# Gated recurrence: the next head's decayed keys made at the sixth level and turned ahead of the head's output, the queries' part made behind the third level

## Chip, cores and metric

One core of one Trainium2 chip. The metric is the device time of one execution in microseconds (us); the kernel before takes 3052.68 us, the median of 3 runs (3050.23 to 3058.72).

## What is computed

Two blocks, each of two layers, on 512 tokens of width 1024. The change touches the first block only: four heads of a gated linear recurrence, beside an attention in three branches. Cut to the recurrence, with 128 channels of keys and of values in a head:

```
def hgrn2_chunkwise(q, log_f, k, v):
    """S_t = diag(f_t) S_{t-1} + k_t v_t^T (k = 1 - f), o_t = S_t^T q_t. q,log_f,k [B,H,T,DK], v [B,H,T,DV]."""
    ...
        b = jnp.cumsum(lfi.astype(jnp.float32), axis=-2)
        diff = b[..., :, None, :] - b[..., None, :, :]
        decay = jnp.exp(jnp.where(causal, diff, -jnp.inf))
        A = jnp.einsum('bhtd,bhsd,bhtsd->bhts', qi, ki, decay)
        o = jnp.einsum('bhts,bhsv->bhtv', A, vi) + jnp.einsum('bhtd,bhdv->bhtv', qi * jnp.exp(b), S)
        b_last = b[..., -1:, :]
        S_new = jnp.exp(b_last[..., 0, :])[..., None] * S + jnp.einsum(
            'bhsd,bhsv->bhdv', ki * jnp.exp(b_last - b), vi)
...
        o_hg = hgrn2_chunkwise(heads(hq, HG_HEADS), log_f, k_hg, heads(hi, HG_HEADS))
        o_hg = rmsnorm(o_hg, hgrn_onorm_g[i]).transpose(0, 2, 1, 3).reshape(B, T, HG_W)
        y_hg = o_hg * jax.nn.sigmoid(hgo) * jax.nn.silu(hz)
```

## The kernel before

**Work and engines.** The kernel is written by hand for each engine: one list of steps, made by `steps_one` for a layer of the first block and `steps_two` for one of the second, is walked by TensorE (PE), ScalarE (ACT) and VectorE (DVE), each of which issues its own part of every step in that order; each runs its own instructions in order and waits at semaphores. A loop runs the first list twice (two layers), then the second list twice.

**The chunks of weights.** The large products are cut into chunks of weights, `tm` steps: `("tm", kind, i, n, ...)` is part i of n of the product `kind`. A chunk of 512 columns is 24 matmuls (4 tiles of tokens, 2 tiles of depth, and 3 products: both operands are split in a high and a low part, `whi`, `wlo`, `xhi`, `xlo`). SyncE (SP) loads a chunk into one of four places of `raw`; ScalarE makes the high part (L2008), GpSimd (POOL) the low part (L2679), three chunks ahead of the product. ScalarE's cast stands at the head of its part of a `tm` step and waits until PE has begun that chunk (`chunk_begun`). On the last chunk of a product ScalarE takes the four tiles out of PSUM: for `go` with three functions each (L1194, L1196, L1197), for `nq` with two scalings and a square (L1209, L1210), which VectorE then sums (L1464).

**The recurrence.** A head's 512 tokens are four chunks of 128. Inside a chunk the matrix A is built in seven levels, where level lv pairs blocks of 64 >> lv tokens, and the diagonal as an eighth. For each level VectorE makes differences of the running log decay `bT` (`level_logs`, L1508 and L1509), ScalarE their exponential (`level_decay`, L1232), VectorE multiplies queries and keys by it (L1535, L1536), PE multiplies the two (L890), and VectorE keeps the valid part of the result in `At` (`keep`, L1514, two levels later; those of the last three come in `step_hg_kv`). Levels alternate between two halves of `dE`, `Ql` and `Kl`. The steps of head h are:

- `hg_prep`: ScalarE makes exp(b) in `eB` (L1237), the decay of keys to their chunk's end in `kdx` (four instructions, L1240) and that of whole chunks in `ebl` (L1241); VectorE makes `qdec` (L1521) and `kdec` (L1522), the decayed queries and keys; PE turns `kdec` (L761, the group "kd"), ScalarE copies it to `kdt` (L1122).
- `hg_level` 0 to 7; `hg_kv`: PE's products of turned keys and values (L903), VectorE's states `S` (L1546 to L1554) with the last three `keep`s.
- `hg_out`: PE's output `o` from `At` and from `qdec` with `S` (L916, L918); then ScalarE's squares (L1254), VectorE's sum, ScalarE's root, and VectorE's scaling and product with the gate (L1563 to L1572).

`hg_turn` comes later. For head 2 the four `z_gate` steps stand among the levels: three functions of ScalarE (L1096, L1079, L1080) and three products of VectorE (L1487, L1488, L1491).

**What sets the order.** `merged_in` spreads the recurrence's steps evenly among the chunks `go` to `kw`. ScalarE and VectorE walk `followed(steps1)`: where the last chunk of a product is followed by `hg_level` or `hg_prep`, these two engines take that step first and the chunk's PSUM tiles after. PE walks the list as it is.

**PSUM.** Groups of the recurrence take banks 4 to 7 in turn, in the order of the list; a group waits until the one before it on its bank was read.

In the texts below "level 6 of head 0" means that `hg_level` step, and go.3, z.1, nq.3, ks.1, kw.1 mean part 3, 1, 3, 1, 1 of those products (go, z and nq have 512 columns, ks 256, kw 280).

Of the kernel before, what the change touches and what calls it, by code (L numbers as in the profile page):

```python
# [28 lines left out]
ALU = mybir.AluOpType  # L29
ACT = mybir.ActivationFunctionType  # L30
AX = mybir.AxisListType.X

P = 128
# [3 lines left out]
TT = T // P  # L37
# [6 lines left out]
HG = 4  # L44
# [214 lines left out]
def steps_one():  # L259
# [3 lines left out]
    side = []  # L263
    for h in range(HG):
        side += [("hg_prep", h)]
        for lv in range(LEVELS + 1):
            side += [("hg_level", h, lv)] + ([("z_gate", lv // 2)] if h == HG - 2 and lv % 2 else [])
        side += [("hg_kv", h), ("hg_out", h)]
# [197 lines left out]
def build(nc, d, out, counts):  # L466
# [3 lines left out]
    with ExitStack() as ctx:  # L470
# [10 lines left out]
        h = sb("h", [P, TT, D])  # L481
# [42 lines left out]
        qT = sb("qT", [P, HG, T], where=one)  # L524
# [5 lines left out]
        eB, kdx, qdec, kdec = (decays[:, i, :] for i in range(4))  # L530
# [3 lines left out]
        ebl = sb("ebl", [P, TT], where=one)  # L534
# [193 lines left out]
        b_ready = signal("b_ready")[0]  # L728
        go_ready = signal("go_ready")[0]
        d_ready, e_ready, qk_ready = signal("d_ready")[0], signal("e_ready")[0], signal("qk_ready")[0]  # L730
        prep_exp, prep_done = signal("prep_exp")[0], signal("prep_done")[0]
        q_ready, k_ready, qr_ready, kc_ready = (signal(n)[0] for n in ("q_ready", "k_ready", "qr_ready", "kc_ready"))
        cin_ready, clo_ready = signal("cin_ready")[0], signal("clo_ready")[0]
# [15 lines left out]
        def tensor_one(pe, l):  # L749
# [157 lines left out]
            def step_hg_out(step):  # L907
                hh = step[1]
                name = ("o", hh)
                pe.wait_ge(*G.evacuated(("kv", hh), l))  # L910
                for lv in range(LEVELS - 2, LEVELS + 1):
                    pe.wait_ge(*G.evacuated(("A", hh, lv), l))
                pe.wait_ge(*G.free(name, l))
                for c in range(TT):
                    o = G.ps(name)[:, c * P:(c + 1) * P]
                    mm = pe.matmul(o, At[:, hh % 2, c, :], v[:, c, hh * P:(hh + 1) * P], start=True, stop=(c == 0))  # L916
                    if c:
                        mm = pe.matmul(o, qdec[:, c * P:(c + 1) * P], S[:, c - 1, :], start=False, stop=True)  # L918
                mm.then_inc(*G.full(name))
# [144 lines left out]
        def scalar_one(act, l):  # L1064
# [168 lines left out]

            def step_hg_prep(step):
                hh = step[1]
                act.wait_ge(*b_ready.at(l, hh + 1))
                nc.scalar.activation(eB[:, :], bT[:, hh, :], ACT.Exp)  # L1237
                for c in range(TT):
                    at = slice(c * P, (c + 1) * P)
                    nc.scalar.activation(kdx[:, at], bT[:, hh, at], ACT.Exp, scale=-1.0, bias=bT[:, hh, (c + 1) * P - 1:(c + 1) * P])  # L1240
                nc.scalar.activation(ebl[:, :], bT[:, hh, P - 1::P], ACT.Exp).then_inc(*prep_exp.up())  # L1241
                level_decay(hh, 0)
                copy_group(kdt[:, :, :].rearrange("p c d -> p (c d)"), ("kd", hh))
# [105 lines left out]
            def step_y_part(step):  # L1349
                qt, g = step[1:]  # L1350
                if g == NKV - 1:
# [5 lines left out]
                     "forget_early": step_forget_early, "forget_late": step_forget_late, "tm": step_tm, "p_turn": step_p_turn, "hg_prep": step_hg_prep,  # L1357
# [11 lines left out]
        def vector_one(dve, l):  # L1369
# [147 lines left out]
            def step_hg_prep(step):  # L1517
                hh = step[1]
                level_logs(hh, 0)
                dve.wait_ge(*prep_exp.at(l, hh + 1))  # L1520
                tt_(qdec[:, :], qT[:, hh, :], eB[:, :], ALU.mult)  # L1521
                tt_(kdec[:, :], kT[:, hh, :], kdx[:, :], ALU.mult).then_inc(*prep_done.up())  # L1522

# [198 lines left out]
            def step_y_part(step):  # L1722
# [6 lines left out]
                if g == NKV - 1:  # L1729
                    dve.wait_ge(*hi_s.next(l))  # L1730
                    tt_(xlo[:, HG:KD, at], by_head(y[qt % 2]), xhi[:, HG:KD, at].bitcast(F32), ALU.subtract).then_inc(*y_done.up())
                    if qt == TT - 1:
# [4 lines left out]
                     "forget_early": step_forget_early, "forget_late": step_forget_late, "tm": step_tm, "p_turn": step_p_turn, "hg_prep": step_hg_prep,  # L1737
# [1100 lines left out]
```

## Time and profile before

| | |
|---|---|
| median of 3 runs | 3052.68 us (3050.23 to 3058.72) |
| the profiled execution, and its span from first to last instruction | 3055.16 us; 3053.2 us |
| granted TensorE clock, mean over the span | 0.958 |
| busy: PE, PE's weight loads, VectorE, ScalarE, GpSimd | 92%, 77%, 40%, 42%, 38% |
| stretch from the recurrence's first head to its last, layer one (88 to 260 us) | 172 us: PE busy 143.57, clock 0.91 |
| the same stretch of layer two (630.5 to 802.5 us) | 172 us: PE busy 143.67, clock 0.91 |

Busy shares are means over the whole program. How long a step takes is read from the stretch in which it stands: there the idle time of PE counts, with what ended it, and the granted clock of PE behind it.

### The profile page before, as it was taken

To read this page: it belongs to the slowest core of one execution; us is meant where nothing else is said; L and a number is where in the kernel's file an instruction comes from. 1 tells how busy PE (TensorE), PEld (TensorE's weight loads), DVE (VectorE), ACT (ScalarE), POOL (GpSimd) and SP (SyncE) were. 2 spreads that over 40 slices of the span, in tenths; PEclk is the share of its full clock that TensorE was granted. 3 is DMA by queue.
4 is the path that set the end of the run, shared out by engine and by line. 5 is a ranking of instruction groups with operands and counts; after the bars stand their busy time and mean duration, and the time that the engine had idled before them with its cause. 6 is when DMAs were issued, how large, how long until landed. Compare 5 with 4: busy or idle time off the path is not lost.

```text
span 3053.2 us, 40445 instructions
## 1 busy us (share of the span) xinstructions
PE 2816.1 (92%) x13636; PEld 2338.1 (77%) x13636; DVE 1222.2 (40%) x2186; ACT 1286.9 (42%) x2191; POOL 1154.3 (38%) x537
## 2 busy tenths in 40 slices
PE   8978789998878999899998999999899999899998
PEld 6768658777766787688786887878778787787887
DVE  4755762375666233443323331313442422232132
ACT  5443654554365352444343442324244443243242
POOL 3313343432234333244352444444234344244442
PEclk9989899999979999899999999999899999999999
DMA  5212103321210232133341233333122333133332
GB/s 147 63 43 70 35 1 90 93 68 42 61 49 1 70 113 76 55 95 98 92 124 48 84 98 95 97 93 112 56 83 84 103 104 103 51 95 97 90 97 97
DMA packets 269779, 242.33 MB, mean 79 GB/s; under 512 B 29377, under 2 KB 201601, under 8 KB 269569
## 3 DMA queue, kind: packets, MB, share of 16 engines
q1 hardware_dynamic: 266672, 235.12, 26.3%
q10 hardware_dynamic: 2896, 4.52, 0.5%
q8 instruction: 118, 1.93, 0.3%
q14 instruction: 93, 0.75, 0.1%
HBM read 237.51 MB, written 2.10 MB: 78 GB/s over the span
## 4 chain that ended last, share of the span: by engine, by line
issue 47%; PE 25%; POOL 25%; DVE 1%; ACT 1%; POOLq 0%; DVEq 0%; ACTq 0%
POOL wlo L2679 23%; PE bank L1867 4%; PE bank L1870 4%; PE bank L1871 4%; PE bank L1806 3%; PE bank L1805 3%; PE bank L1802 3%; PE bank L1757 0%; PE bank L1989 0%; POOL Ql L2671 0%; POOL dE L2671 0%; PE bank L1036 0%; POOL Kl L2671 0%; POOLq L2678 0%; POOL vv L2671 0%
## 5 line engine op out<-in xcount | busy, mean ns | idle before, releaser
L2679 POOL TENSOR_TENSOR wlo<-raw,whi 128x1024 fp32r<-128x1024 f32 (+2 forms) x440 | 1058.5, 2411 | 1709.0 <-ACT whi L2008 1708.8
L2008 ACT CAST whi<-raw 128x1024 fp32r<-128x1024 f32 (+2 forms) x443 | 456.4, 1034 | 738.0 <-PE bank L1867 493.2
L1802 PE MATMUL bank<-xhi,whi 128*128 128x512 f32 x928 | 365.1, 393 | 0.2 <-issue 0.2
L1806 PE MATMUL bank<-xhi,wlo 128*128 128x512 f32 x928 | 363.3, 392 | 0.0
L1805 PE MATMUL bank<-xlo,whi 128*128 128x512 f32 x928 | 363.0, 391 | 0.0
L1867 PE MATMUL bank<-whi,xhi 128*128 128x512 f32 x832 | 331.3, 398 | 12.2 <-DVE xlo L2262 6.5
L1870 PE MATMUL bank<-wlo,xhi 128*128 128x512 f32 x832 | 328.0, 394 | 0.0
L1871 PE MATMUL bank<-whi,xlo 128*128 128x512 f32 x832 | 327.9, 394 | 0.0
L775 PE MATMUL bank<-whi,xhi 128*128 128x512 f32 (+2 forms) x704 | 263.6, 374 | 3.1 <-DVE pT L1391 3.1
L778 PE MATMUL bank<-wlo,xhi 128*128 128x512 f32 (+2 forms) x704 | 257.8, 366 | 0.0
L779 PE MATMUL bank<-whi,xlo 128*128 128x512 f32 (+2 forms) x704 | 257.2, 365 | 0.0
L1802 PEld LDWEIGHTS bank<-xhi,whi 128*128 128x128 f32 x928 | 175.5, 189 | 38.0 <-issue 1.4
L1806 PEld LDWEIGHTS bank<-xhi,wlo 128*128 128x128 f32 x928 | 175.3, 189 | 37.0
L1805 PEld LDWEIGHTS bank<-xlo,whi 128*128 128x128 f32 x928 | 175.5, 189 | 36.1
L1867 PEld LDWEIGHTS bank<-whi,xhi 128*128 128x128 f32 x832 | 158.9, 191 | 46.9 <-issue 7.4
L1871 PEld LDWEIGHTS bank<-whi,xlo 128*128 128x128 f32 x832 | 158.7, 191 | 34.0
L1870 PEld LDWEIGHTS bank<-wlo,xhi 128*128 128x128 f32 x832 | 159.2, 191 | 32.5
L775 PEld LDWEIGHTS bank<-whi,xhi 128*128 128x128 f32 x704 | 136.4, 194 | 24.8 <-DVE pT L1391 3.6
L779 PEld LDWEIGHTS bank<-whi,xlo 128*128 128x128 f32 x704 | 135.2, 192 | 21.0
L778 PEld LDWEIGHTS bank<-wlo,xhi 128*128 128x128 f32 x704 | 136.1, 193 | 19.5
L2371 DVE TENSOR_TENSOR h<-h,bank 128x512 f32<-128x512 f32 x64 | 44.0, 687 | 264.9 <-PE bank L1871 264.9
L1867 PE MATMUL bank<-whi,gT 128*128 128x512 f32 x352 | 139.0, 395 | 9.3 <-DVE gT L2366 9.3
(492 smaller groups left out, 5006.2 us busy)
## 6 DMA issues: line engine op xcount, KB each, us to landing
raw<-in_w_in SPq DMA_DIRECT2D x147, 512.0 KB, 3.7
raw<-in_w SPq DMA_DIRECT2D x132, 512.0 KB, 3.8
raw<-in_w_pg SPq DMA_DIRECT2D x16, 512.0 KB, 3.8
raw<-in_w_o SPq DMA_DIRECT2D x16, 512.0 KB, 3.8
raw<-in_xa_k SPq DMA_DIRECT2D x16, 512.0 KB, 4.0
raw<-in_xa_v SPq DMA_DIRECT2D x16, 512.0 KB, 4.2
raw<-in_xa_q SPq DMA_DIRECT2D x16, 512.0 KB, 3.9
raw<-in_xa_o SPq DMA_DIRECT2D x16, 512.0 KB, 3.8
```

What stands on the lines that cost most here:

```text
L775: mm = pe.matmul(o, a, wh, start=(i == 0 and kk_ == 0), stop=False)
L778: pe.matmul(o, a, wl, start=False, stop=False)
L779: mm = pe.matmul(o, b, wh, start=False, stop=(i == n - 1 and kk_ == nk - 1))
L1802: mm = pe.matmul(o, wh, rhs[0][:, k, :], start=(k == 0), stop=False)
L1805: pe.matmul(o, wh, rhs[1][:, k, :], start=False, stop=False)
L1806: mm = pe.matmul(o, wl, rhs[0][:, k, :], start=False, stop=(k == KD - 1))
L1867: mm = pe.matmul(G.ps(name)[:, :], a, wh, start=(i == 0 and kk_ == 0), stop=False)
L1870: pe.matmul(G.ps(name)[:, :], a, wl, start=False, stop=False)
L1871: mm = pe.matmul(G.ps(name)[:, :], b, wh, start=False, stop=(i == n - 1 and kk_ == nk - 1))
L2008: nc.scalar.copy(whi[:, j % SLOTS, 0:nk * cols], raw[:, j % SLOTS, 0:nk * cols]).then_inc(hi_split, 1)
L2371: tt_(at, at, G.ps(name)[:, :], ALU.add).then_inc(*G.empty(name))
L2679: nc.gpsimd.tensor_tensor(wlo[:, s, 0:n], raw[:, s, 0:n], whi[:, s, 0:n].bitcast(F32), ALU.subtract).then_inc(lo_split, 1)
```

## The change

The step `hg_prep` is divided in three. `hg_key` (ScalarE's four `kdx`, VectorE's `kdec`) of the next head now stands behind level 5, the sixth, of the head before; `hg_query` (ScalarE's `eB` and `ebl`, VectorE's `qdec`) stands behind level 2, the third, of its own head; what is left of `hg_prep` (the logs and the exponential of level 0, PE's turn of `kdec`, ScalarE's copy) stands between `hg_kv` and `hg_out` of the head before. Three semaphores take the place of one: `key_exp`, `query_exp` and `query_done`; PE's `hg_out` now waits for `query_done` too. The steps are one or two more for each head, so `merged_in` also puts them differently among the chunks. The new table entries of the three walks are left out here.

```diff
--- before.py
+++ after.py
@@ -261,11 +261,15 @@
             + tm("nq", "w_in", 2560, 512)
             + tm("ks", "w_in", 3328, 256) + tm("kw", "w_in", 3584, 280))
     side = []
+    side += [("hg_key", 0), ("hg_prep", 0)]
     for h in range(HG):
-        side += [("hg_prep", h)]
         for lv in range(LEVELS + 1):
             side += [("hg_level", h, lv)] + ([("z_gate", lv // 2)] if h == HG - 2 and lv % 2 else [])
-        side += [("hg_kv", h), ("hg_out", h)]
+            if lv == 2:
+                side += [("hg_query", h)]
+            if lv == 5 and h + 1 < HG:
+                side += [("hg_key", h + 1)]
+        side += [("hg_kv", h)] + ([("hg_prep", h + 1)] if h + 1 < HG else []) + [("hg_out", h)]
     hq = fm("hq", "w_in", 0, HG)
     low = [("fm_low", *x) for x in hq[:3]]
     s = low[:2] + [("turn_high", "mix")] + low[2:] + hq[:3] + [("sums", "mix")] + hq[3:] + [("rows", "mix")]
@@ -728,8 +732,9 @@
         b_ready = signal("b_ready")[0]
         go_ready = signal("go_ready")[0]
         d_ready, e_ready, qk_ready = signal("d_ready")[0], signal("e_ready")[0], signal("qk_ready")[0]
-        prep_exp, prep_done = signal("prep_exp")[0], signal("prep_done")[0]
+        key_exp, query_exp, prep_done = (signal(n)[0] for n in ("key_exp", "query_exp", "prep_done"))
         q_ready, k_ready, qr_ready, kc_ready = (signal(n)[0] for n in ("q_ready", "k_ready", "qr_ready", "kc_ready"))
+        query_done = signal("query_done")[0]
         cin_ready, clo_ready = signal("cin_ready")[0], signal("clo_ready")[0]
         cs_ready, ce_done, cp_ready = (signal(n)[0] for n in ("cs_ready", "ce_done", "cp_ready"))
         nm_ready = signal("nm_ready")
@@ -907,6 +912,7 @@
             def step_hg_out(step):
                 hh = step[1]
                 name = ("o", hh)
+                pe.wait_ge(*query_done.at(l, hh + 1))
                 pe.wait_ge(*G.evacuated(("kv", hh), l))
                 for lv in range(LEVELS - 2, LEVELS + 1):
                     pe.wait_ge(*G.evacuated(("A", hh, lv), l))
@@ -1231,14 +1237,23 @@
                 act.wait_ge(*d_ready.next(l))
                 nc.scalar.activation(dE[:, lv % 2, :], dE[:, lv % 2, :], ACT.Exp).then_inc(*e_ready.up())
 
+            def step_hg_key(step):
+                hh = step[1]
+                act.wait_ge(*b_ready.at(l, hh + 1))
+                if hh:
+                    act.wait_ge(*prep_done.at(l, hh))
+                for c in range(TT):
+                    at = slice(c * P, (c + 1) * P)
+                    ins = nc.scalar.activation(kdx[:, at], bT[:, hh, at], ACT.Exp, scale=-1.0, bias=bT[:, hh, (c + 1) * P - 1:(c + 1) * P])
+                ins.then_inc(*key_exp.up())
+
+            def step_hg_query(step):
+                hh = step[1]
+                nc.scalar.activation(eB[:, :], bT[:, hh, :], ACT.Exp)
+                nc.scalar.activation(ebl[:, :], bT[:, hh, P - 1::P], ACT.Exp).then_inc(*query_exp.up())
+
             def step_hg_prep(step):
                 hh = step[1]
-                act.wait_ge(*b_ready.at(l, hh + 1))
-                nc.scalar.activation(eB[:, :], bT[:, hh, :], ACT.Exp)
-                for c in range(TT):
-                    at = slice(c * P, (c + 1) * P)
-                    nc.scalar.activation(kdx[:, at], bT[:, hh, at], ACT.Exp, scale=-1.0, bias=bT[:, hh, (c + 1) * P - 1:(c + 1) * P])
-                nc.scalar.activation(ebl[:, :], bT[:, hh, P - 1::P], ACT.Exp).then_inc(*prep_exp.up())
                 level_decay(hh, 0)
                 copy_group(kdt[:, :, :].rearrange("p c d -> p (c d)"), ("kd", hh))
 
@@ -1517,9 +1532,18 @@
             def step_hg_prep(step):
                 hh = step[1]
                 level_logs(hh, 0)
-                dve.wait_ge(*prep_exp.at(l, hh + 1))
-                tt_(qdec[:, :], qT[:, hh, :], eB[:, :], ALU.mult)
+
+            def step_hg_key(step):
+                hh = step[1]
+                dve.wait_ge(*key_exp.at(l, hh + 1))
+                if hh:
+                    dve.wait_ge(*G.evacuated(("kd", hh - 1), l))
                 tt_(kdec[:, :], kT[:, hh, :], kdx[:, :], ALU.mult).then_inc(*prep_done.up())
+
+            def step_hg_query(step):
+                hh = step[1]
+                dve.wait_ge(*query_exp.at(l, hh + 1))
+                tt_(qdec[:, :], qT[:, hh, :], eB[:, :], ALU.mult).then_inc(*query_done.up())
 
             def step_hg_level(step):
                 hh, lv = step[1:]
```

Where the rows moved, at three places; names of lines differ by what the diff inserts (L1522 is now L1541, L1535 and L1536 are L1559 and L1560, L1508 and L1509 are L1523 and L1524, L1240 is L1247, L890 is L895, L761 is L766).

VectorE at head 0's levels 5 and 6, before (level 6 is the pair on 128x256):

```order
L1535 TENSOR_TENSOR Ql<-qT,dE 128x128x2 [waits e_ready]
L1536 TENSOR_TENSOR Kl<-kT,dE 128x128x2
L1514 COPY_PREDICATED At<-masks,bank 128x512
L1532 REGISTER_ALU [waits filled5]
L1533 REGISTER_ALU [waits emptied4]
L1535 TENSOR_TENSOR Ql<-qT,dE 128x256 [waits e_ready]
L1536 TENSOR_TENSOR Kl<-kT,dE 128x256
```

and with the change:

```order
L1559 TENSOR_TENSOR Ql<-qT,dE 128x128x2 [waits e_ready]
L1560 TENSOR_TENSOR Kl<-kT,dE 128x128x2
L1529 COPY_PREDICATED At<-masks,bank 128x512
L1541 TENSOR_TENSOR decays<-kT,decays 128x512 [waits emptied4,key_exp]
L1556 REGISTER_ALU [waits filled5]
L1557 REGISTER_ALU [waits emptied4]
L1559 TENSOR_TENSOR Ql<-qT,dE 128x256 [waits e_ready]
L1560 TENSOR_TENSOR Kl<-kT,dE 128x256
```

Head 1's `kdec`, with its wait for ScalarE's `key_exp`, now stands ahead of head 0's level 6; on ScalarE the `kdx` that it waits for stands behind the last tile of the product `go`:

```order
L1200 ACTIVATE ghg<-bank,minus 128x512 [waits filled3]
L1202 ACTIVATE ghg<-ghg 128x512 [waits emptied3]
L1080 REGISTER_ALU
L1203 ACTIVATE ghg<-ghg 128x512 [waits act_step]
L1247 ACTIVATE decays<-bT 128x128 [waits prep_done,b_ready]
L1247 ACTIVATE decays<-bT 128x128 x3
L2030 REGISTER_ALU
```

Before, the row behind the last L1197 of `go` was the cast of the next chunk.

PE behind head 0's output (its last products are L918, now L924), before:

```order
L916 MATMUL bank<-v,At 128x128
L918 MATMUL bank<-tB,decays 128x128
L877 REGISTER_ALU
L761 MATMUL bank<-ident,decays 128x128 [waits emptied7,prep_done]
L761 MATMUL bank<-ident,decays 128x128 x3
L754 REGISTER_ALU
L775 MATMUL bank<-whi,xhi 128x512 [waits lo_split]
```

and with the change:

```order
L922 MATMUL bank<-v,At 128x128
L924 MATMUL bank<-tB,decays 128x128
L889 REGISTER_ALU
L895 MATMUL bank<-Ql,Kl 128x128 [waits emptied4,qk_ready]
L895 MATMUL bank<-Ql,Kl 128x128 x3
L889 REGISTER_ALU
L895 MATMUL bank<-Ql,Kl 128x128 [waits emptied5,qk_ready]
L895 MATMUL bank<-Ql,Kl 128x128 x3
L759 REGISTER_ALU
L780 MATMUL bank<-whi,xhi 128x512 [waits lo_split]
```

The turn of head 1's keys is gone from here (it stands one chunk earlier, behind head 0's `hg_kv`); levels 0 and 1 of head 1 stand in its place, ahead of the chunk.

VectorE at head 2's levels 2 and 3 and the four sums of the product `nq`, before:

```order
L1535 TENSOR_TENSOR Ql<-qT,dE 128x32x8 [waits e_ready]
L1536 TENSOR_TENSOR Kl<-kT,dE 128x32x8
L1514 COPY_PREDICATED At<-masks,bank 128x512
L1463 REGISTER_ALU
L1464 TENSOR_REDUCE ssq<-sq 128x2x4 [waits emptied0]
```

and with the change:

```order
L1479 TENSOR_REDUCE ssq<-sq 128x2x4 [waits emptied3]
L1546 TENSOR_TENSOR decays<-qT,decays 128x512 [waits query_exp]
L1523 TENSOR_TENSOR dE<-bT 128x64x4 [waits qk_ready]
L1524 TENSOR_TENSOR dE<-bT 128x64x4
L1554 REGISTER_ALU
L1556 REGISTER_ALU [waits filled4]
L1557 REGISTER_ALU [waits emptied7]
L1559 TENSOR_TENSOR Ql<-qT,dE 128x32x8 [waits e_ready]
L1560 TENSOR_TENSOR Kl<-kT,dE 128x32x8
```

Level 3 of head 2 (the pair on 128x32x8) stood ahead of the sums; now it stands behind them and behind the new `qdec`. PE has this level right behind chunk nq.3 and level 2.

## Rows read from the trace of the kernel before

**Rows 1.** Who waited for whom, TensorE, whole trace: us, times, longest.

```profile
PE bank L761 <- DVE decays L1522: 23.7, 6, 5.8
...
PE bank L890 <- DVE Kl L1536: 17.3, 20, 4.3
PE bank L916 <- DVE At L1514: 15.5, 6, 3.0
```

**Rows 2.** Timeline of TensorE, layer one: start, us, line, operation, [idle before, releaser].

```profile
132.64 1.12 PE L761 MATMUL bank<-ident,decays 128*128 128x128 f32 x4 [5.69 <-DVE decays L1522]
...
168.37 1.22 PE L916 MATMUL bank<-v,At 128*128 128x128 f32 x4 [3.05 <-DVE At L1514]
...
202.60 4.02 PE L890 MATMUL bank<-Ql,Kl 128*128 128x128 f32 x16 [4.32 <-DVE Kl L1536]
...
220.75 0.71 PE L916 MATMUL bank<-v,At 128*128 128x128 f32 x4 [1.67 <-DVE At L1514]
...
228.35 1.11 PE L761 MATMUL bank<-ident,decays 128*128 128x128 f32 x4 [5.77 <-DVE decays L1522]
...
243.34 1.15 PE L890 MATMUL bank<-Ql,Kl 128*128 128x128 f32 x8 [0.80 <-DVE Kl L1536]
```

**Rows 3.** Busy time by stretch: length, PE, PEld, DVE, ACT, POOL, PE clock, DMA, GB/s.

```profile
119.89:125.23 5.34, 5.34 (x25) 4.35 (x24) 2.94 (x6) 3.02 (x5) 2.19 (x1) 1.00 0.01 3
132.64:140.50 7.86, 7.86 (x28) 6.51 (x29) 5.33 (x10) 3.21 (x5) 2.40 (x1) 0.74 0.13 33
168.37:178.35 9.98, 9.98 (x39) 8.43 (x39) 5.17 (x10) 4.11 (x11) 1.30 (x1) 0.70 0.10 29
202.60:210.70 8.10, 7.78 (x41) 7.42 (x41) 6.59 (x12) 3.07 (x5) 1.39 (x1) 0.64 0.05 6
220.75:222.58 1.83, 1.83 (x14) 1.64 (x14) 0.00 (x0) 0.00 (x0) 0.00 (x0) 1.00 1.06 202
```

**Rows 4.** Timeline, chunk go.3: ScalarE's first and last of 12, then TensorE behind it.

```profile
114.30 0.69 ACT L1194 ACTIVATE ghg<-bank,minus 128x512 f32<-128x512 f32 x1
...
121.39 0.63 ACT L1197 ACTIVATE ghg<-ghg 128x512 f32<-128x512 f32 x1
...
118.17 1.05 PE L890 MATMUL bank<-qT,kT 128*128 128x128 f32 x8
```

**Rows 5.** Timeline, the operations that move and one level's logs and products.

```profile
89.24 1.27 ACT L1240 ACTIVATE decays<-bT 128x128 f32<-128x128 f32 x4
...
131.91 0.68 DVE L1522 TENSOR_TENSOR decays<-kT,decays 128x512 f32<-128x512 f32 x1
132.51 0.42 DVE L1508 TENSOR_TENSOR dE<-bT 128x256 f32<-128x256 f32 x1
...
133.51 0.41 DVE L1536 TENSOR_TENSOR Kl<-kT,dE 128x256 f32<-128x256 f32 x1
```

**Rows 6.** Timeline, VectorE at the end of `hg_kv` begun and of `hg_out`, heads 1 and 0.

```profile
164.49 0.83 PE L903 MATMUL bank<-v,tC 128*128 128x128 f32 x6
...
165.57 0.71 DVE L1514 COPY_PREDICATED At<-masks,bank 128x512 f32<-128x512 uint8 x1
...
130.02 0.69 DVE L1572 TENSOR_TENSOR ghg<-ghg,tA 128x512 f32<-128x512 f32 x1
...
174.88 1.54 DVE L1572 TENSOR_TENSOR ghg<-ghg,tA 128x512 f32<-128x512 f32 x1
```

**Rows 7.** Timeline of ScalarE, head 2: gate 0, a level's exponential, first and last of nq.3.

```profile
182.18 0.62 ACT L1096 ACTIVATE et<-nzs 128x512 f32<-128x512 f32 x1
...
187.13 0.63 ACT L1232 ACTIVATE dE<-dE 128x512 f32<-128x512 f32 x1 [3.01 <-DVE dE L1509]
...
190.54 0.84 ACT L1209 ACTIVATE q<-bank,rstd 128x256 f32<-128x256 f32 x2 [0.32 <-PE bank L779]
...
195.35 0.69 ACT L1210 ACTIVATE sq<-bank,rstd 128x512 f32<-128x512 f32 x1
```

**Rows 8.** Timeline, GpSimd's part of a chunk beside two products of VectorE, head 3.

```profile
238.26 2.39 POOL L2679 TENSOR_TENSOR wlo<-raw,whi 128x1024 fp32r<-128x1024 f32 x1 [4.08 <-ACT whi L2008]
...
238.74 2.18 DVE L1535 TENSOR_TENSOR Ql<-qT,dE 128x256 f32<-128x256 f32 x1 [0.40 <-ACT dE L1232]
```

More of the change, by code:

```diff
@@ L1356, in scalar_one @@
                      "turn_low": step_turn_low, "turn_high": step_turn_high, "fm": step_fm,
-                     "forget_early": step_forget_early, "forget_late": step_forget_late, "tm": step_tm, "p_turn": step_p_turn, "hg_prep": step_hg_prep,
+                     "forget_early": step_forget_early, "forget_late": step_forget_late, "tm": step_tm, "p_turn": step_p_turn, "hg_key": step_hg_key, "hg_query": step_hg_query, "hg_prep": step_hg_prep,
                      "hg_level": step_hg_level, "hg_out": step_hg_out, "hg_turn": step_hg_turn,
@@ L1736, in vector_one @@
                      "turn_low": step_turn_low, "turn_high": step_turn_high, "rows": step_rows, "fm": step_fm,
-                     "forget_early": step_forget_early, "forget_late": step_forget_late, "tm": step_tm, "p_turn": step_p_turn, "hg_prep": step_hg_prep,
+                     "forget_early": step_forget_early, "forget_late": step_forget_late, "tm": step_tm, "p_turn": step_p_turn, "hg_key": step_hg_key, "hg_query": step_hg_query, "hg_prep": step_hg_prep,
                      "hg_level": step_hg_level, "hg_kv": step_hg_kv, "hg_out": step_hg_out, "hg_turn": step_hg_turn,
```

## Prediction

> **What bounds the kernel now.** Three views, in this order. The list of who waited for whom: in the recurrence TensorE (PE) waits for VectorE at three kinds of step, the turn of the decayed keys, the levels, and the output; over both layers 23.7, 17.3 and 15.5 us [rows 1], which is 28.3 us a layer. The timeline shows where, and the reader is to see that these are few and long: 5.69 us at head 1's turn, 3.05 at head 1's output, 4.32 at head 2's level 4, 1.67 at head 2's output, 5.77 at head 3's turn [rows 2]. The table of stretches gives what follows each: from the end of the wait the granted clock means 0.74, 0.70 and 0.64 of full speed over 8 to 10 us, so 7.86 x 0.26 = 2.0 us, 3.0 and 2.9 us are lost again, while behind the wait of 1.67 us it is 1.00 [rows 3]. In between PE is full, and it is the chain: what a step of PE gains or loses here the whole program gains or loses. So I count PE's waits and half-speed time, place by place, for one layer, and double it, since the totals of rows 1 are twice the single waits.
>
> **Prices.** A chunk of 512 columns is 5.34 us at full clock [rows 3]; one of 256 or 280 I estimate from it at 2.7 and 2.9. One level of PE is its eight matmuls, 0.9 (1.05 with the modelled end of the last [rows 4]). ScalarE's four key exponentials are 1.27 us, VectorE's product of keys 0.68, and a level's logs with its two products 1.4 (132.51 to 133.92) [rows 5]. Nothing is added or taken out of the work: same matmuls, exponentials and products, no DMA. Only order and waits count.
>
> **The change, place by place** (us a layer; + is slower).
>
> A. Head 0's start: one level fewer stands ahead of go.1, and keys no longer wait behind the logs. About -0.7.
>
> B. Chunk go.3. ScalarE's 12 functions on `go` run from 114.30 to 122.02, and PE ends that chunk at 118.17 [rows 4]: 3.85 us late. Today nothing that PE needs next stands behind them. With the change ScalarE makes head 1's key exponentials behind them (+1.27), VectorE its product of keys (+0.68) and only then head 0's level 6 (its two products, 0.7, half of the 1.4), for which PE waits right behind go.3. 3.85 + 1.27 + 0.68 + 0.7 and some 0.2 of handing over: a wait of 6.7 us that is not there today, and I take 2.0 of half speed behind it, as behind 5.69. +8.7. Queued behind VectorE's waiting instruction are level 6, its `keep` and all of `hg_kv`.
>
> C. Head 1's turn stands right behind `hg_kv` 0 and takes the bank of head 0's level 5, which VectorE reads only in `hg_kv`: at head 1 the products end at 165.32 and that `keep` at 166.28 [rows 6]. +1.0.
>
> D. Head 0's output. Today the turn behind it waits 5.69: 3.75 for the output's own steps (126.95 to 130.71 [rows 6]) and 1.95 for logs and two products. Now level 0 of head 1 stands behind it, and its logs of level 1 and products stand behind the same output steps on VectorE: 3.75 + 1.4, a wait of 5.2. -0.5, with the same 2.0 of half speed. So the first wait that the change is to remove stays.
>
> E. Head 1's output now has nq.1 between `hg_kv` and itself: the 3.05 goes, with 3.0 of half speed. -6.05.
>
> F. Chunk nq.3. The output's steps take 4.6 at head 1 (its last product 1.54 in place of 0.69 [rows 6]); with 1.4 each, levels 0 and 1 of head 2 come 6.2 and 7.6 us after the output's end, the second behind nq.2. Then PE runs nq.3 at once, to 13.9. ScalarE begins gate 0 at 7.4; from gate 0 to the end of level 3's exponential is 5.6 (182.18 to 187.76), and the four tiles of nq.3 are 5.5 (190.54 to 196.04) [rows 7]: 18.8. Then `eB` (0.63, the size of 187.13's), `qdec` 0.68 and logs with products of level 3, 1.4: 21.6. PE has done nq.3 and level 2 at 14.8 and waits 6.8. Level 4 follows 7.6 behind level 3, at 29.2, with a shorter wait than today's 4.32. Today it starts 31.2 us after head 1's output's end (171.4 to 202.60 [rows 2]), of which 7.6 are nq.1 and the turn, now ahead: 23.6. +5.6, in which the half speed is contained.
>
> G. Chunk ks.1. Gate 2 now stands behind this chunk's cast, and key 3 behind gate 2: cast until 1.2, gate 1.95, three products of VectorE 2.15, keys 0.68, level 6's products 0.7, together 6.7 against 2.7 (full) to 4.1 (half speed) for ks.1. +2.5, bounds +1 and +4.
>
> H. Head 2's output loses chunk ks.3 as cover: VectorE needs 3.05 behind `hg_kv` (head 1's wait), of which the turn of head 3's keys fills 0.66; 2.4 against 1.67 [rows 2]. +0.7.
>
> I. Behind it the wait of 5.77 and its 2.0 go. Level 0 of head 3 comes 6.0 after the output, kw.0 covers 2.9: a wait of 3.0, 1.0 more at levels 1 and 2, and between nothing and 2 of half speed, of which I take 0.7. -3.0.
>
> J. Query 3 between kw.1 and level 3. `qdec` falls on GpSimd's part of a chunk. Such a product of VectorE begun at 238.74 ended at 240.92, 0.27 after GpSimd's part (238.26 to 240.65), 2.18 in place of 0.42 [rows 8]. So `qdec` ends some 4.2 after kw.1's start, level 3's products at 5.65, kw.1 at 2.9: a wait of 2.7, 1.1 more at level 4, less today's 0.8 [rows 2] and some 0.5 at this place. +2.5.
>
> What rows 8 show is also a rule: the Trainium skill, "SBUF — State Buffer", section "Who interferes with whom", says that a VectorE instruction with two SBUF inputs and a GpSimd one that reads SBUF exclude each other for the whole instruction. The trace agrees (2.18 against 0.42); without that rule J would be 0.7, the sum below 8.95 a layer, and the time 3070.6.
>
> **The sum** is -0.7 + 8.7 + 1.0 - 0.5 - 6.05 + 5.6 + 2.5 + 0.7 - 3.0 + 2.5 = +10.75 a layer, +21.5 in two. The profiled execution's time, 3055.16, would become 3076.7; against the median of the three runs, 2.5 lower, it is 3052.7 + 21.5 = **3074.2**. Behind the recurrence the steps are the same and PE leads them all, so I let the delay through whole. Bounds: B without half speed 6.7, with 3.0 9.7; F within 2 either way; G 1 to 4; I -3.7 to -1.7; J 0 to 3. Not all fall to one side, so 5.5 to 14 a layer: 3064 to 3081.
>
> **Rivals.**
> 1. *ScalarE is ahead* (faster). If ScalarE stands earlier in its order than I have it at go.3, nq.3 and ks.1, B, F and G vanish and the wins E and I stay: 10.75 - 16.8 = -6.05 a layer, 3040.6. For it: in the stretch of z.0 ScalarE is busy for only 3.02 of 5.34 us [rows 3]. Against: at go.3 rows 4 show it without a gap, and the rows of the changed order put the key exponentials behind the twelfth function. It decides where the last key exponential ends 1.5 us before the chunk's last matmul in place of 5.1 after it; the sum turns when these three places together cost under 6.
> 2. *The waits only change places* (no change). Without half speed behind B (-2.0), F and G at their low ends (-2.0, -1.5), J without the hold of `qdec` (-1.8) and I at -3.7 (-0.7): 2.75 a layer, 3058.2. For it: D shows a wait that only moves, and 1.67 us left the clock at 1.00. Against: 3.05 us did not.
> 3. *More products are held* (slower still). At up to three more places on the path a moved product meets GpSimd's part and lasts 1.76 longer [rows 8]: +5.3 a layer, 3084.8. By the rule of "SBUF — State Buffer" in the Trainium skill each that meets it would. Against: at B and G GpSimd's part follows a cast that by then is over.
>
> **Chances.** The forecast 0.72, rival 1 0.08, rival 2 0.12, rival 3 0.08. The own range of the forecast is 3064 to 3081; to leave out no more than 2 in 10 I stretch it to rival 2 and rival 3 and the 3 us by which runs differ: 3057 to 3087. A measurement of this kernel can tell about 0.3%, 9.2 us, from no change: faster 0.08, same 0.12, slower 0.80.
>
> **What would show it.** Right: in the changed profile PE waits some 6.7 us at a level (L895) behind go.3, 5 us at L895 behind head 0's output, none at head 1's output, nearly 7 at head 2's level 3, and the turns (L766) wait 1 us or less. Total waits of PE at levels rise from 8.7 to 30 or more us a layer, those at turns fall from 11.9 to about 2, those at outputs to 4.5. Wrong: if the level behind go.3 starts without a wait, B and with it the sign of the sum falls; if the waits are there and the time is the same, half speed and the later steps take less than I let through.

## The result, and the profile after

The changed kernel takes 3082.06 us (median of 4 runs, 3075.2 to 3089.79) against 3051.65 for the kernel before (4 runs): ratio 1.0096, 95% interval 1.0066 to 1.0126. It is slower, as forecast (3074.2, range 3057 to 3087), by 30.4 us in place of 21.5.

Who waited for whom, TensorE, whole trace of the changed kernel (us, times, longest), beside [rows 1]:

```profile
PE bank L895 <- DVE Kl L1560: 64.7, 26, 6.5
...
PE bank L922 <- DVE At L1529: 8.8, 4, 3.0
...
PE bank L766 <- DVE At L1529: 4.1, 4, 1.0
```

Waits at turns for the decayed keys (23.7 us before) are gone (4.1 us for a bank stand in their place), those at outputs fell from 15.5 to 8.8, and those at levels rose from 17.3 to 64.7. The change removed what it was aimed at and paid for it at the levels. The timeline of TensorE, layer one, beside [rows 2], shows where:

```profile
122.83 2.07 PE L895 MATMUL bank<-Ql,Kl 128*128 128x128 f32 x8 [6.37 <-DVE Kl L1560]
133.63 0.66 PE L766 MATMUL bank<-ident,decays 128*128 128x128 f32 x4 [1.01 <-DVE At L1529]
146.72 3.67 PE L895 MATMUL bank<-Ql,Kl 128*128 128x128 f32 x16 [5.42 <-DVE Kl L1560]
...
201.88 2.07 PE L895 MATMUL bank<-Ql,Kl 128*128 128x128 f32 x8 [6.45 <-DVE Kl L1560]
210.45 1.15 PE L895 MATMUL bank<-Ql,Kl 128*128 128x128 f32 x8 [3.23 <-DVE Kl L1560]
212.40 2.07 PE L895 MATMUL bank<-Ql,Kl 128*128 128x128 f32 x8 [0.80 <-DVE Kl L1560]
...
220.95 1.30 PE L895 MATMUL bank<-Ql,Kl 128*128 128x128 f32 x8 [1.83 <-DVE Kl L1560]
231.93 0.66 PE L766 MATMUL bank<-ident,decays 128*128 128x128 f32 x4 [1.02 <-DVE At L1529]
233.96 0.71 PE L922 MATMUL bank<-v,At 128*128 128x128 f32 x4 [1.38 <-DVE At L1529]
241.99 3.33 PE L895 MATMUL bank<-Ql,Kl 128*128 128x128 f32 x15 [3.08 <-DVE Kl L1560]
252.26 2.95 PE L895 MATMUL bank<-Ql,Kl 128*128 128x128 f32 x11 [2.57 <-DVE Kl L1560]
...
269.46 1.12 PE L922 MATMUL bank<-v,At 128*128 128x128 f32 x4 [3.04 <-DVE At L1529]
```

In this order: level 6 of head 0 behind go.3 (place B), the turn of head 1 (C), level 0 of head 1 (D), level 3 of head 2 behind nq.3 and then level 4 (F), level 5 and, behind ks.1, level 6 (G), turn and output of head 2 (H), level 0 of head 3 (I), level 3 of head 3 behind query 3 (J), and head 3's output, which waited 3.05 before as well and began at 256.22: 13.24 earlier.

At go.3 the timeline of ScalarE and VectorE reads as the sum had it: the last function on `go`, the key exponentials behind it, the product of keys behind those, and level 6's products last.

```profile
119.50 0.63 ACT L1203 ACTIVATE ghg<-ghg 128x512 f32<-128x512 f32 x1
120.04 1.26 ACT L1247 ACTIVATE decays<-bT 128x128 f32<-128x128 f32 x4
121.33 0.69 DVE L1541 TENSOR_TENSOR decays<-kT,decays 128x512 f32<-128x512 f32 x1 [11.00 <-ACT decays L1247]
...
122.28 0.42 DVE L1560 TENSOR_TENSOR Kl<-kT,dE 128x256 f32<-128x256 f32 x1
```

VectorE sat idle for 11.00 us ahead of its product of keys, with level 6's exponential done since 108.70: a queue in order, with the wrong step at its head.

Busy time by stretch (columns as in [rows 3]; the granted clock stands behind GpSimd's): the recurrence of layer one, the stretches behind B, D and F's second wait, and the one behind G.

```profile
88.00:273.30 185.30, 146.39 (x833) 130.91 (x832) 98.38 (x198) 74.43 (x146) 40.44 (x20) 0.89 0.20 50
122.83:131.79 8.96, 8.96 (x41) 8.01 (x41) 0.50 (x1) 1.05 (x1) 2.40 (x1) 0.81 0.04 4
146.72:155.71 8.99, 8.99 (x41) 8.02 (x42) 6.38 (x14) 3.09 (x6) 2.41 (x1) 0.81 0.03 4
...
210.45:220.95 10.50, 7.87 (x41) 7.49 (x41) 6.03 (x13) 4.25 (x9) 1.38 (x1) 0.67 0.18 50
220.95:226.32 5.37, 5.37 (x32) 5.37 (x33) 1.74 (x3) 2.45 (x4) 1.38 (x1) 0.68 0.09 11
```

Behind B and D 1.7 us each are lost at half speed (8.96 x 0.19), near the 2.0 taken. The last row is what the sum did not have: behind a wait of only 1.83 us the clock means 0.68 for 5.37 us, another 1.7. In [rows 3] the clock is 1.00 behind a wait of 1.67, but that row covers only 1.83 us, up to the next wait.

### The profile page after: what moved, and what is told of

Same layout as the page of the kernel before. It is cut to its first block, busy times and chain, and to the rows that moved or that the text cites. A ratio compares the mean times of both kernels' runs of the same rounds, so it can differ in the third digit from the quotient of the medians.

```text
span 3073.3 us, 40455 instructions
## 1 busy us (share of the span) xinstructions
PE 2815.5 (92%) x13636; PEld 2342.2 (76%) x13636; DVE 1211.6 (39%) x2186; ACT 1286.2 (42%) x2191; POOL 1154.1 (38%) x537
## 4 chain that ended last, share of the span: by engine, by line
issue 47%; PE 25%; POOL 25%; DVE 1%; ACT 1%; POOLq 0%; DVEq 0%; ACTq 0%
POOL wlo L2703 23%; PE bank L1891 4%; PE bank L1895 4%; PE bank L1894 4%; PE bank L1830 3%; PE bank L1826 3%; PE bank L1829 3%; PE bank L1781 1%; PE bank L2013 0%; POOL dE L2695 0%; POOL Ql L2695 0%; PE bank L1042 0%; POOL Kl L2695 0%; POOLq L2702 0%; POOL vv L2695 0%
```

## The experiments

"Wait" is TensorE's in layer one; layer two repeats it where nothing else is said. All ratios are to the kernel before, with 95% intervals. Four of them (level 3 and query 3 moved, gate 2, head 0's output) have intervals that overlap that of the changed kernel; what these four show rests on their traces, not on their times. "A layer" is the time from head 0's first level to the start of head 3's output: 161.9 and 162.1 us before (layers one and two), 175.5 and 175.8 in the changed kernel.

**Key 1 ahead of the tiles of go** (place B). One word in `followed`:

```diff
-        if step[0] == "tm" and step[2] == step[3] - 1 and after[0] in ("hg_level", "hg_prep"):
+        if step[0] == "tm" and step[2] == step[3] - 1 and after[0] in ("hg_level", "hg_prep", "hg_key"):
```

> The changed kernel, but ScalarE makes head 1's key exponentials ahead of the four tiles of the product go (go.3) instead of behind them, and VectorE its product of keys with them; PE's order is the same. My theory (place B): the wait of 6.4 us at level 6 of head 0 is the product of keys standing behind the twelve functions on go; it falls to under 1 us, and with it the 1.8 of half speed, so 8 us a layer and about 16 in all: near 3066. Rival (level 6 waits for something else, such as its own logs or a bank): the wait stays above 5 us and the time at 3082. A third case: the wait goes, but PE meets the same delay at the banks of z.0 or at head 0's kv, because the tiles of go are read out 1.3 later; then less than half of the 16 us shows.

Measured: 3060.15 us, ratio 1.0023 (1.0011 to 1.0035). Level 6 starts without a wait, and the waits behind it stay as they were, but for level 6 of head 2 (3.12 in place of 1.83):

```profile
124.92 0.66 PE L766 MATMUL bank<-ident,decays 128*128 128x128 f32 x4 [1.01 <-DVE At L1529]
138.03 3.79 PE L895 MATMUL bank<-Ql,Kl 128*128 128x128 f32 x16 [5.41 <-DVE Kl L1560]
```

Head 3's output begins 7.90 us earlier than in the changed kernel (261.56 against 269.46), of which 0.5 was there at the first level; a layer is 7.4 and 8.8 us shorter. The theory holds: B is worth 8 us a layer, and its cause is the order of one step against four tiles. The medians differ by 22 us; the 6 beyond these 16 are less than the spread of the changed kernel's runs (3075.2 to 3089.79).

**Level 3 of head 2 ahead of the tiles of nq** (place F).

```diff
+        if step[:2] == ("tm", "nq") and step[2] == 3:
+            out[i:i + 4] = steps[i + 1:i + 4] + [step]
```

(steps i + 1 to i + 3 are level 2, query 2 and level 3.)

> The changed kernel, but ScalarE and VectorE take level 2, query 2 and level 3 of head 2 ahead of the four tiles of nq.3 instead of level 2 alone; PE's order is the same. My theory (place F): level 3's wait of 6.45 us falls to about 1, but the four tiles (5.5) and gate 1 (1.95) still stand ahead of level 4's exponential, so the wait at level 4 (3.2 today) rises to 5 or more; 2 to 4 us a layer are won, near 3075. Rival (the order at nq.3 alone is the cause): level 4 stays at 3.2 and all of F, 6 us a layer, comes back: near 3070. A third case: PE waits at the banks of ks.0 instead, since the tiles are read later; no gain.

Measured: 3076.39 us, ratio 1.0074 (1.0057 to 1.0090). Level 3's wait falls from 6.45 to 0.71, the four tiles of ks.0 each wait for a bank that is read later (0.59 and three times 0.33), and level 4 waits longer, as does level 6 (3.52 in place of 1.83):

```profile
197.09 1.15 PE L898 MATMUL bank<-Ql,Kl 128*128 128x128 f32 x8 [0.71 <-DVE Kl L1563]
198.83 0.39 PE L783 MATMUL bank<-whi,xhi 128*128 128x256 f32 x1 [0.59 <-ACT sq L1219]
...
208.84 4.00 PE L898 MATMUL bank<-Ql,Kl 128*128 128x128 f32 x16 [5.10 <-DVE Kl L1563]
```

Of F only about 2 us a layer come back by this order at head 2's output, and 1.4 and 1.1 at head 3's, less than the 2 to 4 expected. The tiles of `nq` and the gates still have to pass ScalarE and VectorE among head 2's levels; that they are the whole of the rest this run does not show.

**Query 3 ahead of level 2** (place J). Behind the list's end, for ScalarE and VectorE alone in effect, since PE has no part in the step:

```diff
+    i, j = s.index(("hg_level", 3, 2)), s.index(("hg_query", 3))
+    s.insert(i, s.pop(j))
```

> The changed kernel, but ScalarE and VectorE take query 3 ahead of level 2 of head 3 instead of behind it and behind kw.1's cast; PE's order is the same. My theory (place J): the decayed queries are held by GpSimd's part of the chunk behind kw.1's cast; made earlier they last 0.7 in place of over 2, the wait of 2.57 us at level 3 of head 3 falls under 1, level 2 gains 0.7 of waiting, and 2 to 3 us a layer are won: near 3077. Rival (level 3's wait is the levels' own chain, logs, exponential and products behind the cast): the wait stays at 2 or more and the time at 3082, or above by the 0.7 at level 2.

Measured: 3073.38 us, ratio 1.0059 (1.0037 to 1.0081). The wait of 2.57 at level 3 is gone, level 2 waits 0.68, and a layer is 3.4 and 4.0 us shorter. The timeline of the changed kernel (first two rows) and of this one (third) shows the product that moved:

```profile
247.86 2.37 POOL L2703 TENSOR_TENSOR wlo<-raw,whi 128x1024 fp32r<-128x1024 f32 x1 [7.82 <-ACT whi L2032]
...
248.45 2.34 DVE L1546 TENSOR_TENSOR decays<-qT,decays 128x512 f32<-128x512 f32 x1 [2.94 <-ACT ebl L1253]
```

```profile
245.26 0.69 DVE L1548 TENSOR_TENSOR decays<-qT,decays 128x512 f32<-128x512 f32 x1 [0.64 <-ACT ebl L1255]
```

The same product lasts 2.34 us where it begins 0.59 behind GpSimd's part and 0.69 where GpSimd is idle. The Trainium skill, "SBUF — State Buffer", section "Who interferes with whom", has the two exclude each other; the trace agrees.

**Gate 2 behind level 6 of head 2** (places G and H).

```diff
+    if ("z_gate", 2) in out:
+        out.remove(("z_gate", 2))
+        out.insert(out.index(("hg_level", 2, 6)) + 1, ("z_gate", 2))
     return out
```

> The changed kernel, but ScalarE and VectorE take gate 2 behind level 6 of head 2 instead of ahead of key 3; PE's order is the same. My theory (places G and H): the wait at level 6 of head 2 (1.83 us) falls under 0.7, and the half speed behind it goes too, the granted clock of the 5 us behind it rising from 0.68 to over 0.9, so 1.5 to 3 us a layer are won, near 3077. Rival (the half speed there stems from the longer waits at levels 3 and 4 ahead of it): the wait falls but the clock behind it stays under 0.75, and under 1.5 us a layer are won. A third case: gate 2 now stands ahead of level 7 and kv and delays the turn and output of head 2 by what it won.

Measured: 3075.25 us, ratio 1.0060 (1.0034 to 1.0085). Level 6 starts without a wait:

```profile
219.31 1.05 PE L898 MATMUL bank<-Ql,Kl 128*128 128x128 f32 x8
```

The clock of the 5 us from 217.50 on means 0.87 and behind 220.50 1.00, and head 3's turn begins at 228.69 where it began at 231.93, although this execution was 0.31 behind at level 3 (202.19 against 201.88): 3.5 us, 1.8 of wait and 1.7 of half speed. The gate's new place costs nothing at turn and output (1.02 and 1.38, as before). So gate 2 ahead of key 3 costs 3.5 where 2.5 was taken, and the half speed there was left out of the sum. The rival falls: the longer waits at levels 3 and 4 are still there (6.46 and 3.18), and the clock behind level 6 is 1.00.

**Head 0's output behind levels 0 and 1 of head 1** (place D), for ScalarE and VectorE.

```diff
+    if ("hg_out", 0) in out:
+        out.remove(("hg_out", 0))
+        out.insert(out.index(("hg_level", 1, 1)) + 1, ("hg_out", 0))
     return out
```

> The changed kernel, but ScalarE and VectorE take their part of head 0's output (squares, sum, root, two products) behind levels 0 and 1 of head 1; PE's order is the same. My theory (place D): the wait of 5.42 us at level 0 of head 1, and the 5.69 us at the turn before the change, is these steps of the output standing ahead on VectorE, not the making of the keys; the wait falls under 0.7, the half speed behind it (1.7) goes, and under 1.5 us comes up at level 2 behind z.2: 5 to 7 us a layer, near 3070. Rival (level 0 itself is late, by its logs, exponential and products or by PE's turn): the wait stays above 3 us. A third case: the output's steps then delay level 2 of head 1 by more than z.2 covers, and the wait only changes place.

Measured: 3071.84 us, ratio 1.0063 (1.0043 to 1.0084). Level 0 of head 1 no longer waits:

```profile
141.65 1.95 PE L898 MATMUL bank<-Ql,Kl 128*128 128x128 f32 x16
```

Level 2 and level 3 wait 0.18 and 1.52, since one log difference was held beside GpSimd's part (2.62 us). So the 5.42 here was VectorE's steps of the output standing ahead of what PE needs. That the 5.69 at the turn before the change had the same cause follows from the order, where the same steps stood ahead of the keys; no run tried it alone. The gain shows unevenly in the profiled execution: a layer is 6.7 us shorter in layer two, but 0.4 in layer one, where the clock was lower elsewhere (0.75 against 0.84 in the 11 to 12 us behind go.3, 0.82 against 0.88 behind level 0 of head 3).

**The moves, with the chunks where they stood before.** The list is merged as in the kernel before, and key, query and turn are moved afterwards, so that the chunks keep their places among levels, kv and out.

```diff
...
+        if x[0] == "hg_out" and x[1] + 1 < HG:
+            out += [("hg_prep", x[1] + 1)]
         out += [x]
+        if x[0] == "hg_level" and x[2] == 2:
+            out += [("hg_query", x[1])]
+        if x[0] == "hg_level" and x[2] == 5 and x[1] + 1 < HG:
+            out += [("hg_key", x[1] + 1)]
```

> The same moves (keys behind level 5 of the head before, queries behind level 2, the turn between kv and out), but the chunks go to kw stand among the levels, kv and out where they stood in the kernel before. My theory: what costs is where the chunks came to stand by the spreading, not the moves: the key is made ahead of go's tiles, z.1 covers the output chain of head 0, and kd1 waits for nothing. Then the 6.4 at level 6 of head 0, the 5.4 at level 0 of head 1 and the 6.45 at level 3 of head 2 are under 1 us each; head 1's output still waits about 2.4 and level 0 of head 3 takes a wait of about 5 in place of the turn's 5.77. About 8 us a layer below the kernel before: near 3036, ratio 0.995. Rival (the moves themselves cost, wherever the chunks stand: three steps with a wait each in place of one, keys and queries ahead of level products): 3065 or more, with waits of 3 us or more behind the new steps.

Measured: 3045.95 us, ratio 0.9983 (0.9959 to 1.0007): 36 us below the changed kernel and not to be told from the kernel before. The rival falls; so does my size of the gain (8 us a layer; 3.7 showed behind layer one's recurrence and 1.3 behind layer two's). Level 6 of head 0 and level 3 of head 2 wait for nothing, but level 0 of head 1 waits 2.06 (the output's last product, 2.81 us beside GpSimd's part, is not covered by z.1), level 6 of head 1 waits 2.52 (key 2 stands behind the tiles of z), levels 4 and 6 of head 2 4.46 and 2.05, and level 0 of head 3 7.62:

```profile
134.41 1.16 PE L903 MATMUL bank<-Ql,Kl 128*128 128x128 f32 x8 [2.06 <-DVE Kl L1568]
...
225.74 2.08 PE L903 MATMUL bank<-Ql,Kl 128*128 128x128 f32 x8 [7.62 <-DVE Kl L1568]
```

**The moves, laid out by hand.** The spreading is replaced by a table, one part behind each chunk from go.0 to kc.1 (k, p, L, q, v, o, g stand for key, prep, level, query, kv, out, gate), and ScalarE and VectorE take `hg_out` of heads 0 to 2 behind level 1 of the next head. VectorE's gates 1 to 3, which now stand behind head 3's output, also wait until that output has been read.

```diff
...
+    side = """k0 p0 L00 L01|L02 q0 L03|L04 L05 k1 L06|L07 v0|p1 o0|L10 L11|L12 q1 L13 L14 k2|L15 L16 L17|g0 v1|p2 o1 L20|
+L21 L22|L23|L24 L25 q2|k3 L26|L27 v2|p3 o2|L30 L31|L32 q3 L33|L34 L35 L36|L37 v3|o3 g1|g2 g3"""
...
+            out.insert(out.index(("hg_level", h + 1, 1)) + 1, ("hg_out", h))
```

> The same moves of keys, queries and turns, but every step of the recurrence laid out by hand among the chunks: keys 1 and 2 ahead of go.3 and z.3, the VectorE and ScalarE part of each output behind levels 0 and 1 of the next head, a chunk between kv and out of every head (kc.0 for head 3), one gate behind head 1's levels and the other three behind head 3's output, two levels to a chunk. My theory: all of the loss, and most of what the kernel before waits in the recurrence, is a matter of what stands ahead of what on ScalarE and VectorE; each wait of B, D, F, G, I, J falls under 1.5 us, the outputs' waits under 1, and 15 to 25 us a layer are won on the kernel before: 3000 to 3022. Rival (VectorE as a whole is the bound beside the levels, some 2.1 us each with what is kept, so that waits only change places): the sum of PE's waits at levels, turns and outputs stays near 28 us a layer and the time within 10 us of the kernel before. A third case: the gates behind head 3 delay the normed queries, and what is won comes back as a longer wait at their turn (3.3 today).

Measured: 3001.99 us, ratio 0.9852 (0.9826 to 0.9878), 80 us below the changed kernel. Both the theory and the third case came true: in the recurrence no wait but one (2.41, level 2 of head 3) is above 1.6, and the turn of the normed queries waits 9.61 us in place of 3.35, because gates stand ahead of their product on VectorE (the next run moves them).

**The gates back among the levels.** The same table with g1 behind L26, and g2 and g3 behind L36, and without the gates' added wait:

```diff
-L21 L22|L23|L24 L25 q2|k3 L26|L27 v2|p3 o2|L30 L31|L32 q3 L33|L34 L35 L36|L37 v3|o3 g1|g2 g3"""
+L21 L22|L23|L24 L25 q2|k3 L26 g1|L27 v2|p3 o2|L30 L31|L32 q3 L33|L34 L35 L36 g2 g3|L37 v3|o3|"""
```

> The layout by hand, but gates 1 to 3 no longer stand behind head 3's output: gate 1 behind level 6 of head 2, gates 2 and 3 behind level 6 of head 3, where VectorE was idle for about 5 us each. My theory: the wait for the normed queries, 9.6 us with the gates behind head 3, falls back to about 3.4, as in the kernel before, and no wait in the recurrence grows by more than 1: some 6 us a layer, 2988 to 2994. Rival (the gates cost about as much wherever they stand, since VectorE has no room): waits at levels or outputs of heads 2 and 3 grow by 2 us or more a layer, and the time stays at 3000 or above.

Measured: 2992.38 us, ratio 0.9823 (0.9799 to 0.9848): the fastest kernel of the study, 56 us below the kernel before. The first row is the largest wait left in layer one's recurrence (the difference of logs ahead of it, begun at 208.71, lasted 2.59 us), the second the turn of the normed queries; the window is that recurrence, 149.50 us where the changed kernel took 185.30, at a clock of 0.98.

```profile
212.43 1.15 PE L894 MATMUL bank<-Ql,Kl 128*128 128x128 f32 x8 [2.41 <-DVE Kl L1559]
...
251.50 3.47 PE L765 MATMUL bank<-ident,q 128*128 128x128 f32 x16 [3.35 <-DVE q L1609]
```

```profile
88.00:237.50 149.50, 139.37 (x880) 125.31 (x879) 107.73 (x195) 73.42 (x146) 42.90 (x21) 0.98 0.26 65
```

This window holds one chunk more than the changed kernel's: head 3's output now stands behind kc.0.

**The layout without the moves.** The kernel before, its prep undivided, with such a table, and the output's steps in their old order:

```diff
...
+    side = """p0 L00 L01|L02 L03|L04 L05 L06|L07 v0|o0|p1 L10 L11|L12 L13 L14|L15 L16 L17|g0 v1|o1|
+p2 L20 L21 L22|L23|L24 L25|L26 g1|L27 v2|o2|p3 L30 L31|L32 L33|L34 L35 L36 g2 g3|L37 v3|o3|"""
```

> The kernel before, with its undivided prep (keys and queries of a head made together behind the output of the head before), laid out by hand among the chunks in the same manner: a chunk between kv and out, and one between out and the next prep. It tells the layout from the moves. My theory: most of the gain is the layout, but without the moves each turn of heads 1 to 3 stands behind the output's steps and its own products on VectorE, 5.7 us and more, which a chunk of 5.34 (2.9 at head 3) does not cover: waits of 1 to 4 us at the three turns, 8 to 16 us in all slower than the layout with the moves: 2998 to 3010. Rival (the moves are worth nothing once the chunks are laid out): within 3 us of the layout with the moves. Second rival (the moves carry the gain): 3030 or more.

Measured: 3012.43 us, ratio 0.9888 (0.9870 to 0.9906). The turns wait as expected:

```profile
134.75 0.44 PE L760 MATMUL bank<-ident,decays 128*128 128x128 f32 x2 [2.43 <-DVE decays L1521]
176.62 0.66 PE L760 MATMUL bank<-ident,decays 128*128 128x128 f32 x4 [1.16 <-DVE decays L1521]
...
216.91 1.12 PE L760 MATMUL bank<-ident,decays 128*128 128x128 f32 x4 [3.64 <-DVE decays L1521]
```

Part of these waits are products held beside GpSimd's part: a difference of logs of 2.62 us (130.54) ahead of the first, the output's last product, 1.54 and 1.65 in place of 0.69, ahead of the other two. In the layout with the moves a difference is held as long ahead of head 1's level 0 (122.09), and PE waits for nothing there.

Of the 56 us, 36 are the layout, and 20 are what the moves and the output's later place are worth once the chunks cover them; no run tells these two apart. But for level 0 of head 2 the levels stand behind the same chunks in both tables. So the moves are not what cost (they came out even where the chunks stood as before); the spreading that came with them was.

## Why the prediction was right, and where a size was off

The sign and the mechanism were forecast, and most waits: 6.7 at B (6.37), 1.0 at C (1.01), 5.2 at D (5.42), none at E, 6.8 at F (6.45), 3.0 at I (3.08), 2.7 at J (2.57). A layer's waits are 32.4 at levels (30 or more), 2.1 at turns for the decayed keys (2) and 4.4 at outputs (4.5). For the sum I compare the starts of the same work in both timelines, less the chunks that stand between; us a layer, half speed included. A single place is known to some 0.3, since where a chunk is taken to begin shifts its neighbours; the sum is the 13.24 by which head 3's output begins later.

| place | forecast | measured |
|---|---|---|
| A head 0's start | -0.7 | -0.7 |
| B go.3 | +8.7 | +8.1 |
| C turn of head 1 | +1.0 | +1.2 |
| D head 0's output | -0.5 | -1.0 |
| E head 1's output | -6.05 | -6.5 |
| F nq.3, to level 4 | +5.6 | +6.75 |
| G level 4 to head 2's kv | +2.5 | +4.2 |
| H head 2's output | +0.7 | +0.8 |
| I and J, head 3 | -0.5 | +0.4 |
| sum | +10.75 | +13.25 |

- **G was mis-sized.** I took the wait and no half speed behind it, because [rows 3] show 1.00 behind a wait of 1.67, in a row of only 1.83 us. It was there (0.68 over 5.37 us); with the gate moved, wait and half speed went together, 3.5 us of the 4.2. The rest is near the 0.80 that level 5 now waits, less the 0.32 that level 6 waited before; the half speed behind level 4 lost no more than before (0.67 with PE busy for 7.87 us, 0.64 with 7.78). The wait is as short as 1.83 where the chunk ahead of it, ks.1, ran at half speed: in the runs with key 1 and with query 3 moved, where the clock from level 4 to level 6 means 0.84, level 6 waits 3.12 and 3.22, and the clock behind it is 0.68 again.
- **F was 1.15 too small, and I and J together 0.9.** F's level 3 came as forecast, 21.8 us after head 1's output (21.6; the terms of its 18.8 add to 18.5, and the other 0.3 is not worked out there), but level 4 followed 8.6 behind it where 7.6 was taken. At I and J the first waits are those of the sum, the 1.0 and 1.1 more that it took at the levels behind them did not come, and what was taken for half speed (0.7 at I, none at J) was short: the clock means 0.78 over 7.70 us behind I and 0.75 over 6.88 behind J, some 1.7 us each.
- **"I let the delay through whole" held only nearly.** The delay is 13.2 us behind layer one's recurrence and 16.9 at the start of layer two: the attention between them has the same waits, at a lower clock (0.91 against 0.93). Behind layer two's recurrence it is 30.4 (829.24 against 798.85), as it happens the difference of the medians. In the profiled execution 10.5 of these come back in the second block, whose steps are the same: its 8561 matmuls keep PE busy for 1840.87 us in place of 1853.34, at a mean clock of 0.98 in place of 0.97. In those of the experiments the same block ends between 3.5 us later and 10.5 earlier than it began, against the kernel before; why it differs from one execution to the next no run shows. So it is luck that the profiled execution is 20.0 us slower (3075.2 against 3055.16), so near the sum's 21.5.
- **Rival 1** (ScalarE is ahead) fell at go.3, where the last key exponential ended at 121.30, 4.8 us after the last matmul of the chunk. **Rival 2** (waits only change places) fell in the change, but the experiments on F, and on the gates, show that it is half the truth for head 2: 6.45 became 0.71 and 5.10. **Rival 3** (more products are held) fell too: at B and G the product of keys was not held (0.69 us), J was, as in the sum, and two more moved products were held (key 0 for 1.82 us, query 1 for 1.85) without a wait above 1.07 behind them. Products held beside GpSimd's part on the path came where the experiments moved steps (2.62 and 2.81 us).
- The term that paid for the change was E, and E needed only a chunk between kv and out, not the moved keys: in the layout without the moves the outputs of heads 1 and 2 wait 0.23 at most.

## What to carry to other kernels

Where a planner spreads steps evenly among large chunks, adding or cutting a step moves every chunk behind it; read the new order of each engine's queue before counting the gain, and look first at a step that waits for a long run of another engine's work and now stands ahead of what the bound engine needs. Cover the long serial chains (an output's norm, a state's update) with a chunk each, take short products that PE waits for ahead of them, and put filler work (gates) where the engine that does it was idle.

## What the hardware showed that was not expected

- VectorE's products hold GpSimd's part as well as the other way round, and a run of them, one behind another, keeps it waiting. With query 3 moved, GpSimd's part of a chunk, 2.38 us elsewhere, took 3.56: it was issued during a run of VectorE's products and ended 2.2 us behind the last of them (250.79 + 0.41 to 253.43). The copy under a mask ran through beside it in 0.73, and the next difference of logs, which reads one tensor twice, was held for 1.95 in place of 0.41. With head 0's output moved, the same shows again: GpSimd's part, begun at 145.01 during a product that ended at 145.57, took 2.81, and the difference of logs behind that product 2.62. The rows with query 3 moved:

```profile
249.79 0.41 DVE L1525 TENSOR_TENSOR dE<-bT 128x256 f32<-128x256 f32 x1
249.87 3.56 POOL L2705 TENSOR_TENSOR wlo<-raw,whi 128x1024 fp32r<-128x1024 f32 x1 [8.61 <-ACT whi L2034]
...
250.79 0.41 DVE L1562 TENSOR_TENSOR Kl<-kT,dE 128x256 f32<-128x256 f32 x1
251.13 0.73 DVE L1531 COPY_PREDICATED At<-masks,bank 128x512 f32<-128x512 uint8 x1
251.76 1.95 DVE L1525 TENSOR_TENSOR dE<-bT 128x256 f32<-128x256 f32 x1
```

- The clock does not follow the length of the last wait alone: it means 1.00 over 7.36 us behind a wait of 2.52 (level 6 of head 1, with the chunks where they stood before), but 0.68 over 5.37 us behind 1.83 in the change, and 0.61 over 5.57 us, with a wait of 1.52 among them, behind 2.41 in the fastest kernel. A wait removed at one place can also leave the half speed to show at another (the output behind levels: 6.7 us won in one layer, 0.4 in the other).
